# A hybrid attention and RWKV-7 backbone: the chunks' first gram moved ahead of the attention norms, and two activation chunks of the feed-forward split into parts early

**Trace summary.** One profiled execution on the slowest core, in us unless ns is written; L12 is line 12 of the kernel. 1 busy time (PEld: TensorE's weight loads), 2 busy tenths in 40 slices (PEclk: granted clock), 3 DMA queues, 4 the chain that ended last, 5 costly groups with the idle time before them and its releaser, 6 DMA issues.

```text
span 2445.3 us, 43516 instructions
## 1 busy us (share of the span) xinstructions
PE 2276.9 (93%) x17639; PEld 1730.5 (71%) x17639; DVE 1586.2 (65%) x1871; ACT 1289.1 (53%) x1556; POOL 166.8 (7%) x162
## 2 busy tenths in 40 slices
PE   5999878898999999999688899999999999999997
PEld 2446457645888786556577678888888888888886
DVE  3474556524333333675464379898989898989897
ACT  3341456503222223433465267777777777777774
POOL 0000044300000000000353000000000000000000
PEclk9999989999999999999799989999999999999998
DMA  7221600142322226221000869999999999999997
GB/s 290 69 86 69 253 25 4 72 172 87 103 93 97 87 84 232 69 87 52 2 21 8 323 216 366 345 363 344 366 340 370 342 366 341 365 341 368 343 367 257
DMA packets 234853, 500.45 MB, mean 205 GB/s; under 512 B 9446, under 2 KB 78332, under 8 KB 227676
## 3 DMA queue, kind: packets, MB, share of 16 engines
q1 hardware_dynamic: 232544, 484.24, 55.1%
q10 hardware_dynamic: 2172, 14.20, 1.5%
HBM read 492.12 MB, written 6.29 MB: 204 GB/s over the span
## 4 chain that ended last, share of the span: by engine, by line
PE 88%; DVE 4%; ACT 3%; issue 2%; DMA 1%; POOL 1%; ACTq 0%; DVEq 0%; POOLq 0%
PE ps L603 18%; PE ps L604 17%; PE ps L605 17%; PE ps L692 11%; PE ps L596 7%; PE ps L885 7%; PE ps L631 2%; PE ps L1180 1%; PE ps L1223 1%; PE ps L1030 1%; PE ps L1189 1%; ACT tail L1567 1%; PE ps L920 1%; POOL tail L2415 1%; PE ps L1082 1%
## 5 line engine op out<-in xcount | busy, mean ns | idle before, releaser
L2319 DVE TENSOR_TENSOR weight_parts<-front,weight_parts 128x2048 fp32r<-128x2048 f32 x336 | 768.0, 2290 | 101.1 <-ACT weight_parts L1686 97.3
L1686 ACT ACTIVATE weight_parts<-front 128x2048 fp32r<-128x2048 f32 x336 | 643.6, 1919 | 252.3 <-PE ps L605 252.2
L603 PE MATMUL ps<-weight_parts,token_parts 128*128 128x512 f32 x1344 | 533.7, 397 | 1.8 <-issue 1.8
L604 PE MATMUL ps<-weight_parts,token_parts 128*128 128x512 f32 x1344 | 525.4, 391 | 0.0
L605 PE MATMUL ps<-weight_parts,token_parts 128*128 128x512 f32 x1344 | 525.2, 391 | 0.0
L603 PEld LDWEIGHTS ps<-weight_parts,token_parts 128*128 128x128 f32 x1344 | 253.2, 188 | 55.9 <-DVE weight_parts L2319 4.5
L605 PEld LDWEIGHTS ps<-weight_parts,token_parts 128*128 128x128 f32 x1344 | 253.0, 188 | 54.5
L604 PEld LDWEIGHTS ps<-weight_parts,token_parts 128*128 128x128 f32 x1344 | 253.4, 189 | 49.1
L692 PE MATMUL ps<-front,tail 128*128 128x512 f32 (+3 forms) x704 | 281.8, 556 | 6.5 <-ACT front L1389 4.4
L692 PEld LDWEIGHTS ps<-front,tail 128*128 128x128 f32 (+1 forms) x704 | 132.6, 191 | 146.6 <-issue 138.7
L885 PE MATMUL ps<-tail 64*64 64x64 f32 (+1 forms) x6976 | 170.4, 235 | 55.2 <-POOL tail L2415 15.8
(11 more groups left out here) (268 smaller groups left out, 2413.2 us busy)
## 6 DMA issues: line engine op xcount, KB each, us to landing
front<-in_exp_w SPq DMA_DIRECT2D x345, 1024.0 KB, 7.1
tail<-in_ffn_w SPq DMA_DIRECT2D x30, 1024.0 KB, 5.1
tail<-in_ada_w SPq DMA_DIRECT2D x27, 1024.0 KB, 8.6
tail<-in_w_in SPq DMA_DIRECT2D x24, 1024.0 KB, 5.1
front<-in_ada_w SPq DMA_DIRECT2D x21, 1024.0 KB, 11.2
tail<-in_w_out SPq DMA_DIRECT2D x8, 1024.0 KB, 5.3
parked_x<-front ACTq DMA_DIRECT2D x2, 2048.0 KB, 11.0
front<-parked_x ACTq DMA_DIRECT2D x2, 2048.0 KB, 7.9
```

The costliest lines, as they stand in the source:

```text
L603: mm(view, a_hi, b_hi, start=start, stop=False)
L604: mm(view, a_lo, b_hi, start=False, stop=False)
L1686: f_(whi[k % PARTS], at(A_RING2 + (k % RING2) * SLOT2, SLOT2), ACT.Copy).then_inc(cnt["act"].sem, 1)
L2319: ins = v.tensor_tensor(wlo[k % PARTS], at(A_RING2 + (k % RING2) * SLOT2, SLOT2), whi[k % PARTS], ALU.subtract)
```

**Old kernel.**

| what | value |
|---|---|
| median of 3 runs | 2449.52 us (2445.6 to 2450.75) |
| the profiled execution | 2447.52 us, its span 2445.3 us |
| TensorE (PE) busy | 2276.9 us, 93% |
| VectorE (DVE) busy | 1586.2 us, 65% |
| ScalarE (ACT) busy | 1289.1 us, 53% |
| chain of waits that ended last | PE 88%, DVE 4%, ACT 3%, issue 2%, DMA 1%, POOL 1% |
| mean granted TensorE clock | 0.967 of full speed |

**Task.**

```python
pl = _split_in(h @ w_in[l]); pc = _split_in(hc @ w_in[l])
att_l, att_c = _diff_attention_group(...)     # ends in _rms_norm(o, g, SUBLN_EPS) per head
rw_l, rw_c, v_raw = _rwkv_group(...)          # state S, per token: s*w + (s@-kk)(kk*a) + v k
x = x + gt1 * (jnp.concatenate([att_l, rw_l], axis=-1) @ w_out[l])
h = _rms_norm(x, norm2_g[l]) * (1.0 + sc2) + sh2
x = x + gt2 * _channel_mixer(h, l, ...)       # l = 0: (silu(h @ w1) * (h @ w3)) @ w2, D_FF = 2816
```

**Change tried.** In both layers TensorE makes the first gram of the chunks right after attention's last outputs, and the sums of squares after it; the wait for all banks moves from before the grams to before the first level. ScalarE takes the roots after its second `removal`, and VectorE makes layer 0's third modulation at the start of the next step. In the dense feed-forward the parts of activation chunks 0 and 1 are made before the last pair of up-projection blocks, into the token-row tensors, which are not used in that stage; the first weight tile of the second product feeds its two output blocks in turns, chunk by chunk; the banks of the outputs are taken two at a time; and VectorE makes the low half of the third weight tile of the second product after the low parts of the activations.

```diff
 A_RING2 = A_X + 4096
+EARLY = D // NTOK
...
         assert A_TAIL + 2 * PARTS * SLOT2 + 2 * DC * NTOK <= A_RING
+
+        def ff_parts(k):
+
+            if k < EARLY:
+                return tuple(htok_high[:, part, k * NTOK:(k + 1) * NTOK] for part in range(2))
+            return h_hi[:, k % DC, :], h_lo[:, k % DC, :]
 
...
                         ada_turn(1)
+            def attention_norms(l):
+
+                banks.turn = 0
                 if l == 0:
                     ada_turn(2)
                 for h in range(CC):
...
             def chunks(l):
-                banks.all_free(pe)
+                for b in (P_OUT, P_OUT + 1):
+                    pe.wait_ge(banks.free[b], banks.uses[b])
                 pe.wait_ge(ev("rates_used"), 8 * (l + 1))
                 pe.wait_ge(ev("values_final"), CC * (l + 1))
 
...
                     small(("XT", l, n, b), of(T1), of(XT[n % 2]), P_X, crossed)
 
                 for n in range(-2, STEPS):
+                    if n == -1:
+                        banks.all_free(pe)
                     inv, seq_, pre = 0 <= n + 1 < STEPS, n >= 0, n + 2 < STEPS
                     m, y = n % 2, seq_ and with_y(l, n)
                     if inv:
                         level(1, n + 1)
                     if pre:
                         gram(n + 2, 0)
+                    if n == -2:
+                        attention_norms(l)
                     if inv:
                         doubled(1, n + 1)
...
...
                                            (h_hi[:, k, :], h_lo[:, k, :]), k == 0, k == DC - 1)
                         banks.fill(ins, (nm, 2 * j + q))
 
-                f2 = [banks.take(pe, ("f2", c)) for c in range(DC)]
+                f2 = {}
                 for part, chunks_ in enumerate(W2_PARTS):
                     for j in range(4):
                         hi, lo = parts(UP_TILES + 4 * part + j, len(chunks_))
-                        for q in range(2):
-                            cols_ = slice(q * P, (q + 1) * P)
-                            for n, k in enumerate(chunks_):
-                                if j == 0 and q == 0:
-                                    pe.wait_ge(ev("ff_lo"), k + 1)
-                                ins = in_parts(f2[2 * j + q][:, :], (hi[:, n, cols_], lo[:, n, cols_]),
-                                               (h_hi[:, n, :], h_lo[:, n, :]), k == 0, k == FC - 1)
-                                if j == 3 and q == 1 and k < chunks_[-1]:
-                                    ins.then_inc(ev("ff_used"), 1)
-                            if part == len(W2_PARTS) - 1:
+                        if part == 0:
+                            f2.update({c: banks.take(pe, ("f2", c)) for c in (2 * j, 2 * j + 1)})
+                        steps = list(itertools.product(range(2), chunks_))
+                        if part == 0 and j == 0:
+                            steps.sort(key=lambda step: step[1])
+                        for q, k in steps:
+                            n, cols_ = k % DC, slice(q * P, (q + 1) * P)
+                            if j == 0 and q == 0:
+                                pe.wait_ge(ev("ff_lo"), k + 1)
+                            ins = in_parts(f2[2 * j + q][:, :], (hi[:, n, cols_], lo[:, n, cols_]), ff_parts(k),
+                                           k == 0, k == FC - 1)
+                            if j == 3 and q == 1 and k < chunks_[-1]:
+                                ins.then_inc(ev("ff_used"), 1)
+                            if k == FC - 1:
                                 banks.fill(ins, ("f2", 2 * j + q))
-                            elif q == 1:
-                                ins.then_inc(ev("w2_tile"), 1)
+                        if part < len(W2_PARTS) - 1:
+                            ins.then_inc(ev("w2_tile"), 1)
 
             def route():
                 def token_rows(t):
...
                     elif (l, n) == (0, 18):
                         ada_row(2)
+            def attention_norms(l):
+
                 t0 = first(l)
                 for h in range(CC):
...
                     if pre:
                         removal(n + 2, 1)
+                    if n == -2:
+                        attention_norms(l)
                     if inv:
                         doubled(3, n + 1)
...
                 f_(whi[m], at(A_RING2 + m * SLOT2, SLOT2), ACT.Copy).then_inc(ev("first_hi"), 1)
 
             def feed_forward():
+                def high(part, k):
+                    n = k % DC
+                    banks.released(act, ("w3", k))
+                    if part == 0 and k >= EARLY:
+                        banks.see(act, ("w3", FC - 1))
+                    elif part and n < DC - 1:
+                        act.wait_ge(ev("ff_used"), (DC - 1) * (part - 1) + n + 1)
+                    elif part:
+                        act.wait_ge(ev("w2_tile"), 4 * part)
+                    f_(ff_parts(k)[0], ff[:, k, :], ACT.Copy).then_inc(ev("ff_hi"), 1)
+
                 for j in range(FC // 2):
+                    if j == FC // 2 - 1:
+                        for k in range(EARLY):
+                            high(0, k)
                     for c in (2 * j, 2 * j + 1):
                         bank = banks.see(act, ("w1", c))
                         if c >= 2:
...
                 t = UP_TILES + PARTS
                 for part, chunks_ in enumerate(W2_PARTS):
 
-                    for n, k in enumerate(chunks_):
-                        banks.released(act, ("w3", k))
-                        if part == 0:
-                            banks.see(act, ("w3", FC - 1))
-                        elif n < DC - 1:
-                            act.wait_ge(ev("ff_used"), (DC - 1) * (part - 1) + n + 1)
-                        else:
-                            act.wait_ge(ev("w2_tile"), 4 * part)
-                        f_(h_hi[:, n, :], ff[:, k, :], ACT.Copy).then_inc(ev("ff_hi"), 1)
+                    for k in chunks_[EARLY if part == 0 else 0:]:
+                        high(part, k)
                     for _ in range(ffn_ahead[part]):
                         ffn_high(t)
                         t += 1
...
                         values(l, n)
                     if (l, n) == (0, 13):
                         modulation(1)
-                if l == 0:
-                    modulation(2)
-
             def chunks(l):
                 t0 = first(l)
                 every = lambda t: t.rearrange("p a b c -> p (a b c)")
                 idb = idc.unsqueeze(1).broadcast_to([P, 2 * CC, CH])
-                for h in range(CC):
-                    banks.released(dve, ("on", l, h))
 
                 flat = lambda t, d: t[:, d].rearrange("p a b -> p (a b)")
 
...
                 for n in range(-2, STEPS):
                     inv, pre = 0 <= n + 1 < STEPS, n + 2 < STEPS
+                    if n == -1:
+                        for h in range(CC):
+                            banks.released(dve, ("on", l, h))
+                        if l == 0:
+                            modulation(2)
                     for b in range(1, 3):
                         if inv:
                             level(b, n + 1)
...
                 modulation(3)
+
+                def low(k):
+                    hi, lo = ff_parts(k)
+                    dve.wait_ge(ev("ff_hi"), k + 1)
+                    v.tensor_tensor(lo, ff[:, k, :], hi, ALU.subtract).then_inc(ev("ff_lo"), 1)
+
                 for j in range(FC // 2):
+                    if j == FC // 2 - 1:
+                        for k in range(EARLY):
+                            low(k)
                     for c in (2 * j, 2 * j + 1):
                         bank = banks.see(dve, ("w1", c))
                         dve.wait_ge(ev("ff_sig"), c + 1)
...
                         bank = banks.see(dve, ("w3", c))
                         banks.released(dve, ("w1", c))
                         banks.done(v.tensor_tensor(ff[:, c, :], ff[:, c, :], bank, ALU.mult), ("w3", c))
-                    ffn_low(2 * j + 4)
-                t = UP_TILES + PARTS
+                    if j < FC // 2 - 1:
+                        ffn_low(2 * j + 4)
+                t = UP_TILES + PARTS - 1
                 for part, chunks_ in enumerate(W2_PARTS):
-                    for n, k in enumerate(chunks_):
-                        dve.wait_ge(ev("ff_hi"), k + 1)
-                        v.tensor_tensor(h_lo[:, n, :], ff[:, k, :], h_hi[:, n, :], ALU.subtract
-                                        ).then_inc(ev("ff_lo"), 1)
-                    for _ in range(ffn_ahead[part]):
+                    for k in chunks_[EARLY if part == 0 else 0:]:
+                        low(k)
+                    for _ in range(ffn_ahead[part] + (part == 0)):
                         ffn_low(t)
                         t += 1
                 add_gated(lambda c: ("f2", c), 0, 40)
```

**Outcome.** The edit hardly moved the run time (-0.45%).

| what | before | after |
|---|---|---|
| median | 2445.29 us (9 runs, 2439.74 to 2450.75) | 2435.70 us (9 runs, 2426.99 to 2441.59) |
| ratio after / before | | 0.9955, 95% interval 0.9940 to 0.9971 |
| the profiled execution | 2447.52 us, span 2445.3 us | 2441.59 us, span 2439.4 us |
| TensorE busy | 2276.9 us | 2281.1 us |
| mean granted TensorE clock | 0.967 | 0.968 |

The change makes the kernel 9.6 us (0.4%) faster by the medians, and between 7 and 15 us by the interval. The profiled executions differ by only 5.9 us; the profiled one of after is the slowest of its nine.

What follows compares the result with a forecast made beforehand. TensorE was taken to bound the kernel, busy for 93% of the span; 6.4 + 2.8 + 3.3 = 12.5 us would take it from 2449.5 to 2437.0 us, 8 times in 10 between 2432 and 2443 us.

Steps and rivals of the forecast that it cites:

- The feed-forward: Second product of the dense feed-forward: TensorE's hole shrinks from 5.08 to 0.5 us, no slow stretch; gain about 6.4 us.
- Layer 0's chunks: Start of layer 0's chunks: first gram ahead of the sums, second gram 3.1 us earlier, first level about 2.8 us earlier.
- Layer 1's chunks: Start of layer 1's chunks: same reordering, second gram no longer waits until 1179.96; gain 3.3 us.
- nothing behind these places has a fixed date: After the three places: chunks and expert part both wait on compute, so the 12.5 us gain should stay.
- The strongest way to the other side: Moved roots and bank wait delay the first level; some 100 feed-forward matmuls at 0.43 us, ending at 2457 us; slower 0.03.

Runs made afterwards that it cites:

- the grams alone: Changed kernel with the feed-forward's edits taken back, so only the first gram moves ahead of the sums of squares in both layers: 2437.16 us, ratio 0.9969.
- the feed-forward's part alone: Changed kernel with the chunks' edits taken back on all three engines, so both layers' chunks start in the old order: 2441.09 us, ratio 0.9983.
- the blocks in turn: Changed kernel with the first weight tile's two output blocks made one after the other: 2430.84 us, ratio 0.9942; run again, 2436.68 us, ratio 0.9953.
- the roots first: Changed kernel with ScalarE's roots put ahead of the second removal instead of behind it: 2435.24 us, ratio 0.9951.

**Why the prediction was right, and where it was off.**

Forecast were 2437 us, a range of 2432 to 2443 us, and a gain of 12.5 us from 2449.5. Measured were 2435.7 us and a gain of 9.6 us from 2445.3. The time lies in the range partly because two differences cancel: the kernel before was 4.2 us faster over nine runs than over the first three, and the gain was 2.9 us smaller than forecast.

**The main cause of the gain** is that TensorE no longer waits in three places of its own chain. (1) At the start of the dense feed-forward's second product it waited 5.08 us for the first activation parts and then ran 3.4 us at 0.53 of its clock; now it waits 0.59 us and the clock stays up. From the last up-projection matmul to the last matmul of the second product the kernel went from 126.5 to 120.6 us. (2) and (3) At the start of the chunks of both layers the first gram runs ahead of attention's sums of squares: from attention's last output block to the first level 18.98 to 15.71 us and 15.65 to 12.09 us. Alone, the feed-forward's part gave 2441.1 us beside 2444.0 us of the kernel before (ratio 0.9983, with an interval that reaches 1.0002), and the grams alone 2437.2 us (0.9969). What shows the cause are the stretches: each part alone brought its stretches to the length that they have together (361.2 us of feed-forward; 15.7 and 12.1 us), and left the others near the old one (19.0 and 16.2 us at the chunks without the moved grams, 367.1 us of feed-forward without its part).

**The feed-forward, forecast 6.4 us, measured 6.0.** The forecast's own terms (a hole of 5.08 us shrunk to 0.5, and 1.7 us for the slow stretch) add up to 6.3. The step said that twelve matmuls of early work (2.7 us) would cover most of the time until the third chunk's low part, which was expected 3.6 us after the last up-projection matmul. The first matmul on that chunk started 3.7 us after it (825.74 to 829.43), with a hole of 0.59 us for the 0.5 forecast, and no slow stretch. A part of this is the order on VectorE: before, it made a weight tile's low half ahead of the first activation's low part,

```profile
826.00 2.29 DVE L1794 TENSOR_TENSOR weight_parts<-tail,weight_parts 128x2048 fp32r<-128x2048 f32 x1 [1.31 <-ACT weight_parts L1361]
```

and the first matmul on activations made behind the up-projections started 5.47 us after the last up-projection matmul (823.57 to 829.04); now it is 3.7 us. The difference, 1.8 us, is an estimate of what moving that low half gave; no run took it back alone. That both output blocks are needed for this is shown: with the two blocks one after the other only six matmuls cover the time, the hole is 1.94 us, and 1.5 us after its end the clock fell to half for 3.4 us; the feed-forward stretch was 364.7 us in two traces, against 361.2 to 361.8 us in four with the blocks together.

On this the Trainium skill, in "TensorE: Matmul & The Clock Gate", section "What's actually happening", says that a gate passes the full clock (2.4 GHz) or half of it (1.2 GHz) by how busy the array has been of late. The traces agree on both levels: a clock of 0.53 behind the hole of 5.08 us, 1.00 behind that of 0.59 us.

**Layer 0's chunks, forecast 2.8 us, measured 3.3.** The second gram was expected right behind the sums, 3.1 us earlier; counted from attention's last output block it came 3.6 us earlier (11.65 to 8.03 us). The half microsecond was missed because TensorE used to wait 0.78 us there for ScalarE's copy of a modulation row, and the first gram now fills that wait as well. The forecast took 0.3 us off because ScalarE's roots, moved behind the second removal, would end after GpSimd's masks. So it came in the trace: the roots end at 322.75, VectorE's read of the modulation's bank, which waits for them, at 323.17, and the first level starts at 323.32. That is 0.4 us after the end of the mask it needs; before, it started 0.1 us after it. But the roots' place cost nothing: with them put ahead of the removal the level started only 0.04 us sooner (15.67 us), released by the mask and again 0.4 us after its end. In layer 1 the changed kernel shows the same 0.4 us with the roots long done. What holds the level there was not found.

**Layer 1's chunks, forecast 3.3 us, measured 3.6.** The second gram came 3.3 us earlier, as forecast (8.20 to 4.86 us after the start of the last output block), and it now takes 1.11 us instead of 1.63, since TensorE no longer idles ahead of it and the clock has not fallen. Here the moved roots matter: put ahead of the removal they cost 0.8 us.

**The step that held only in part: nothing behind these places has a fixed date, so "the gain should stay".** The three places give 12.8 us in the traces, but the whole time gained 9.6 us by the medians (interval 7 to 15), and the first pair of traces only 5.9 us. One piece was given back in both traces of the changed kernel: between the second product and attention's last output block in layer 1, where nothing was changed, 222.9 us in place of 221.7, with a fall of the clock (0.55 over 3.8 us) behind a hole of 3.13 us that the kernel before has too, there without a fall. Such pieces can be larger: the same stretch took 228.9 us, at a clock of 0.95 against 0.98, in the trace with the feed-forward's part alone, which may be part of why that kernel gained only 2.9 us. The forecast reckoned with waits and dates and put the clock in unchanged stretches at nothing. That leaves 11.6 us. In the first pair of traces the rest of the difference lies in the chunk loops, which ran 4.1 and 2.1 us longer after the change. That looked like a gain given back, but the loops' lengths do not follow the order: a second execution of the same changed kernel took 160.5 us for the loop that had taken 168.2 us, and six traces of the other kernels, in new and old order, lie between 162.9 and 164.1 us. In these loops TensorE is busy for 81 to 85% of the time in pieces of a microsecond, and single stretches at half clock come and go from one execution to the next.

Over all 117 executions with a known mean clock a line, fitted with a level of its own for each kernel in each group of runs, has 1.6 us of time for each 0.001 of mean granted clock, and accounts for three quarters of the variance (correlation -0.86). Brought to a clock of 0.970 along that line (mean and standard error), before is at 2443.4 ± 0.3 and 2444.2 ± 0.6 us in its two groups of runs, the changed kernel at 2434.5 ± 0.8 us, the feed-forward's part alone at 2438.5 ± 0.6 us and the grams alone at 2437.2 ± 1.0 us. So measured, the change is worth 9 to 10 us and its parts 4.9 and 6.2 us. This takes out the clock that the feed-forward keeps (3.4 us at half clock, 0.0007 of the mean, 1.1 us) and also the fall ahead of layer 1's last output block, which is as large and of the other sign. Some 2 to 3 us between these 9 to 10 and the 11.6 us stay open; they are two to three times the standard errors.

**The strongest way to the other side** was that the moved roots and the wait for all banks delay the first level, and that a low clock then lasts over some 100 matmuls of the feed-forward's products (2457 us). It did not occur: the first level came 3.3 and 3.6 us earlier, and in all traces the fall behind the hole, where there was one, lasted no longer than 3.4 us.

**What to carry to other kernels.**

When an engine that sets the time waits for the first of many prepared operands, prepare only the first few ahead, into storage that is idle at that point, and order the consumer so that these few feed as many of its output blocks as are open: two chunks for two blocks covered 2.7 us here, for one block 1.4 us, and only the second was followed by a fall of the clock. Independent work that stands behind a drain of banks can be put on the other side of it, so that the other engines' share of it runs under the drain. And judge changes of 0.1 to 0.3% by the length of the stretch they touch, read in the trace from a fixed instruction to a fixed instruction: here the feed-forward's repeated to 0.1 us between executions of one kernel, while whole times of one kernel spread over 0.3 to 1.0% and once put the kernel that idles 1.35 us longer 5 us ahead. Then read the stretches that were not touched as well: one of them held 1.2 us of a gain of 12.8, and 7.2 us in another kernel, by the clock alone.

**What the runs showed of the hardware.**

A hole of 1.94 us in a TensorE that was otherwise fully busy was followed by a fall of the clock; it came 1.5 us after work had begun again, and the clock stayed at half for 3.4 us (both traces of that kernel). A hole of 0.59 us was not followed by a fall in any of four traces. So the fall need not coincide with the hole, and its cost, about 1.7 us (3.4 us at half clock), is nearly that of the hole itself.

The length of a hole does not decide alone. In layer 1's attention all eight traces have the same hole of 3.13 us ahead of the same eight matmuls. In four of them (before, the grams alone, the blocks in turn twice) these took 1.97 us, with the clock at 1.00; in both of the changed kernel 2.5 us, and in the feed-forward's part alone and the roots first 3.75 us.

A table load of ScalarE took 1.28 us and the first root started 1.30 us after it had begun (319.03 to 320.33), directly behind a copy that ended at 319.01. The Trainium skill, in "ScalarE: Activation LUTs", section "What ACT_TABLE_LOAD costs", gives about 1283 ns for the load, with which the trace agrees, and a drain of about 1380 ns on top. Here no such time shows between the copy, the load and the root, so the measured 1.3 us stands for this switch.
